# The last output chunk of a two-block kernel computed in two column groups

**Profile.** The page is one execution under the profiler, slowest core; times in us unless marked ns, Lnnn a source line. Parts: engine busy times, 40 slices in busy tenths (PEclk is TensorE's granted clock), DMA queues, the critical chain, the costliest instruction groups (busy, mean ns, idle before and its releaser), DMA issues.

```text
span 1437.6 us, 19794 instructions
## 1 busy us (share of the span) xinstructions
PE 1405.9 (98%) x6934; PEld 1175.3 (82%) x6934; DVE 1190.0 (83%) x1533; ACT 708.1 (49%) x1039; POOL 141.2 (10%) x233
## 2 busy tenths in 40 slices
PE   6999999999999999999999999999999999999996
PEld 4778888888888788888888888878888888888885
DVE  6899899888998889898878789988797877667566
ACT  5554434755435644444455553464345545465441
POOL 1111011003100001110011100010010002110000
PEclk9999999999999999999999999999999999999999
DMA  9999999888996899999977799589799688775762
GB/s 356 412 411 415 413 403 384 314 310 301 413 415 214 297 346 382 403 377 367 350 227 253 241 347 407 192 295 357 255 348 341 211 312 273 230 251 174 266 192 98
DMA packets 101624, 450.97 MB, mean 314 GB/s; under 512 B 11729, under 2 KB 16161, under 8 KB 77857
## 3 DMA queue, kind: packets, MB, share of 16 engines
q1 hardware_dynamic: 68690, 247.63, 48.2%
q0 software_dynamic: 25584, 185.63, 33.4%
q10 hardware_dynamic: 7264, 16.55, 3.1%
HBM read 447.62 MB, written 2.15 MB: 313 GB/s over the span
## 4 chain that ended last, share of the span: by engine, by line
PE 87%; DVE 5%; DMA 3%; issue 2%; ACT 1%; POOL 0%; DVEq 0%; SPq 0%; ACTq 0%
PE bank L879 16%; PE bank L881 16%; PE bank L880 16%; PE bank L862 15%; PE bank L860 8%; PE bank L814 3%; PE bank L816 3%; PE bank L815 3%; PE bank L1109 2%; DVE gw L1660 2%; DMA raw<-in_t_steps 2%; PE bank L1067 2%; DVE w_lo L1652 2%; PE bank L858 1%; PE bank L827 1%
## 5 line engine op out<-in xcount | busy, mean ns | idle before, releaser
L1190 ACT CAST w_hi<-raw 128x1024 fp32r<-128x1024 f32 x436 | 457.6, 1051 | 611.0 <-PE bank L881 286.8
L1635 DVE TENSOR_TENSOR w_lo<-raw,w_hi 128x1024 fp32r<-128x1024 f32 x360 | 438.5, 1225 | 176.4 <-ACT w_hi L1190 174.9
L1660 DVE CUSTOM_DVE_ANT_0 gw<-gw,c_act 128x2048 f32<-128x2048 f32 x176 | 402.3, 2287 | 0.2 <-DMA gw<-in_t_mod 0.2
L880 PE MATMUL bank<-w_lo,act_parts 128*128 128x512 f32 x1024 | 398.8, 389 | 0.0
L879 PE MATMUL bank<-w_hi,act_parts 128*128 128x512 f32 x960 | 386.5, 403 | 0.6 <-issue 0.5
L881 PE MATMUL bank<-w_hi,act_parts 128*128 128x512 f32 x960 | 375.0, 391 | 0.0
L862 PE MATMUL bank<-act_parts,w_hi 128*128 128x512 f32 x960 | 338.4, 395 | 0.0
L860 PE MATMUL bank<-act_parts,w_lo 128*128 128x256 f32 x1024 | 276.9, 281 | 0.0
L880 PEld LDWEIGHTS bank<-w_lo,act_parts 128*128 128x128 f32 x1024 | 192.6, 188 | 38.0
L862 PEld LDWEIGHTS bank<-act_parts,w_hi 128*128 128x128 f32 x960 | 180.1, 188 | 39.2
L881 PEld LDWEIGHTS bank<-w_hi,act_parts 128*128 128x128 f32 x960 | 180.2, 188 | 38.9
(11 more groups left out here) (197 smaller groups left out, 1073.7 us busy)
## 6 DMA issues: line engine op xcount, KB each, us to landing
raw<-in_t_steps SPq DMA_DIRECT2D x464, 512.0 KB, 6.5
gw<-in_t_mod POOLq DMA_DIRECT2D x96, 1024.0 KB, 8.2
gw<-in_t_ada POOLq DMA_DIRECT2D x48, 1024.0 KB, 8.4
gw<-in_t_kv_mod POOLq DMA_DIRECT2D x32, 1024.0 KB, 8.2
area<-gate_rows ACTq DMA_DIRECT2D x3, 1024.0 KB, 13.3
bias<-forget_sums ACTq DMA_DIRECT2D x16, 192.0 KB, 6.4
area<-in_ln_g ACTq DMA_DIRECT2D x2, 1024.0 KB, 8.1
area<-in_ln_b ACTq DMA_DIRECT2D x2, 1024.0 KB, 12.2
```

The costliest lines, as they stand in the source:

```text
L880: nc.tensor.matmul(dst, hi, w_lo[:, j % SLOTS, k], start=False, stop=False)
L1190: nc.scalar.copy(w_hi[:, b], raw[:, j % SLOTS]).then_inc(hi_ready, 1)
L1635: nc.vector.tensor_tensor(w_lo[:, j % SLOTS], raw[:, j % SLOTS], w_hi[:, j % LEAD].bitcast(F32), ALU.subtract).then_inc(lo_ready, 1)
L1660: nc.vector.tensor_tensor_reduce(out=w, in0=w, in1=c_act[:].rearrange("p (t n) -> p t n", t=TT), scale=1.0, scalar=0.0, op0=ALU.mult, op1= ...
```

**Old kernel.**

| what | before |
|---|---|
| time, median of 3 runs | 1442.14 us (1441.98 to 1442.36) |
| profiled execution: its time / span of its records | 1439.39 us / 1437.6 us |
| TensorE busy (matmul) | 1405.9 us, 98% of the span |
| VectorE busy | 1190.0 us, 83% |
| ScalarE busy | 708.1 us, 49% |
| granted TensorE clock, mean | 0.997 |
| chain of waits, share of TensorE | 87% |

**Reference program.**

```python
y = forgetting_attention(h, b_w_in[l - N_A], b_w_out[l - N_A], k_sh, v_sh, F_sh)
x = layer_norm(DN_ALPHA * x + gate[:, None] * y, ln_g[l], ln_b[l])

def layer_norm(x, g, b):
    xf = x.astype(jnp.float32)
    mu = jnp.mean(xf, axis=-1, keepdims=True)
    var = jnp.mean(jnp.square(xf - mu), axis=-1, keepdims=True)
    y = (xf - mu) * lax.rsqrt(var + EPS)
    return (y * g.astype(jnp.float32) + b.astype(jnp.float32)).astype(x.dtype)
```

**Change tried.** The second tile of the last chunk is computed in two passes over the 16 blocks: first columns 0 to 383, then columns 384 to 511. The second pass adds up in the bank of the first chunk's tile 0, which has been read by then. VectorE scales, adds and takes statistics for each of the two parts, so tile 1 has five groups of statistics. The output of tile 1 is normed at its end and stored in three pieces (1024, 512 and 512 columns) where there were two of 1024.

```diff
+LAST_COLS = 128
-        stats = sb("stats", [P, TT, 4, 6])
+        stats = sb("stats", [P, TT, 5, 6])
+        last_parts = ((0, slice(0, CHUNK)), (1, slice(0, CHUNK - LAST_COLS)), (1, slice(CHUNK - LAST_COLS, CHUNK)))
+        last_bank = acc_banks[0]
+        out_parts = [(0, 0, D // 2), (0, D // 2, D), (1, 0, D // 2), (1, D // 2, D - CHUNK), (1, D - CHUNK, D)]
...
-            for n in range(2 * TT):
-                tt, cols = n // 2, slice(n % 2 * D // 2, (n % 2 + 1) * D // 2)
+            for n, (tt, begin, end) in enumerate(out_parts):
                 sp.wait_ge(resid_ready, 2 * TT + n + 1)
-                sp.dma_start(out[0, tt * P:(tt + 1) * P, cols], resid[:, tt, cols]).then_inc(stored, 16)
-            sp.wait_ge(stored, 16 * 2 * TT)
+                sp.dma_start(out[0, tt * P:(tt + 1) * P, begin:end], resid[:, tt, begin:end]).then_inc(stored, 16)
+            sp.wait_ge(stored, 16 * len(out_parts))
...
-            def tile_products(c, j, k, tt, w=None):
+            def tile_products(c, j, k, tt, w=None, cols=slice(0, CHUNK)):
                 kt = STEP_KT * j + k
                 w = w_hi[:, j % LEAD] if w is None else w
-                dst = acc_banks[2 * c + tt][:]
+                dst = last_bank[:, cols] if cols.start else acc_banks[2 * c + tt][:, cols]
                 hi = act_hi[:, kt, tt * P:(tt + 1) * P]
                 lo = act_lo[:, kt, tt * P:(tt + 1) * P]
-                nc.tensor.matmul(dst, hi, w[:, k], start=(kt == 0), stop=False)
-                nc.tensor.matmul(dst, hi, w_lo[:, j % SLOTS, k], start=False, stop=False)
-                return nc.tensor.matmul(dst, lo, w[:, k], start=False, stop=(kt == KT - 1))
+                nc.tensor.matmul(dst, hi, w[:, k, cols], start=(kt == 0), stop=False)
+                nc.tensor.matmul(dst, hi, w_lo[:, j % SLOTS, k, cols], start=False, stop=False)
+                return nc.tensor.matmul(dst, lo, w[:, k, cols], start=False, stop=(kt == KT - 1))
...
                 pe.wait_ge(evacuated, evac_at(p))
-                for tt in range(TT):
+                for tt, cols in last_parts:
+                    if cols.start:
+                        pe.wait_ge(evacuated, evac_at(p) + TT)
                     for j in range(STEPS):
                         if tt == 0:
                             pe.wait_ge(lo_ready, PAIR_STEPS * p + STEPS + j + 1)
+                        w = early_hi[:, j] if j < LEAD else w_hi[:, j % LEAD]
                         for k in range(STEP_KT):
-                            last = tile_products(1, j, k, tt, early_hi[:, j] if j < LEAD else None)
-                        if tt == TT - 1:
+                            last = tile_products(1, j, k, tt, w, cols)
+                        if cols.stop == CHUNK and tt == TT - 1:
                             last.then_inc(half_used, 1)
-                    if tt == 0:
+                    if (tt, cols) != last_parts[-1]:
                         last.then_inc(tile_done, 1)
...
-                cols = slice(D - CHUNK, D)
-                for tt in range(TT):
-                    if tt == 0:
-                        dve.wait_ge(tile_done, 3)
+                for n, (tt, part) in enumerate(last_parts):
+                    cols = slice(D - CHUNK + part.start, D - CHUNK + part.stop)
+                    if n < len(last_parts) - 1:
+                        dve.wait_ge(tile_done, 3 + n)
                     else:
                         dve.wait_ge(half_used, PAIR_STEPS * PAIRS)
-                    nc.vector.tensor_tensor(side[:, tt], acc_banks[2 * c + tt][:], area[:, K, 0, cols], ALU.mult
-                                            ).then_inc(evacuated, 1)
+                    nc.vector.tensor_tensor(side[:, tt, part], (last_bank if part.start else acc_banks[2 * c + tt])[:, part], area[:, K, 0, cols],
+                                            ALU.mult).then_inc(evacuated, 1)
...
-                    nc.vector.bn_stats(stats[:, tt, 3], resid[:, tt, cols]).then_inc(measured, 1)
-                    dve.wait_ge(measured, TT + 8 + 6 + tt + 1)
-                    link(nc.vector.bn_aggr(moments[:, tt], stats[:, tt]))
+                    nc.vector.bn_stats(stats[:, tt, 3 + (part.start > 0)], resid[:, tt, cols]).then_inc(measured, 1)
+                    if part.stop < CHUNK:
+                        continue
+                    groups = 5 if part.start else 4
+                    dve.wait_ge(measured, TT + 8 + 6 + n + 1)
+                    link(nc.vector.bn_aggr(moments[:, tt], stats[:, tt, 0:groups]))
...
-                    for n, x in enumerate(half_row):
-                        dve.wait_ge(normed, 4 * TT + 2 * tt + n + 1)
-                        nc.vector.scalar_tensor_tensor(out=resid[:, tt, x], in0=resid[:, tt, x],
-                                                       scalar=rstd[:, tt:tt + 1], in1=shift[:, x],
+                    for begin, end in (b[1:] for b in out_parts if b[0] == tt):
+                        dve.wait_ge(normed, 4 * TT + 2 * tt + (1 if end <= D // 2 else 2))
+                        nc.vector.scalar_tensor_tensor(out=resid[:, tt, begin:end], in0=resid[:, tt, begin:end],
+                                                       scalar=rstd[:, tt:tt + 1], in1=shift[:, begin:end],
                                                        op0=ALU.mult, op1=ALU.add).then_inc(resid_ready, 1)
```

More of the change, by code:

```diff
@@ L1842, in last_pair @@
                         dve.wait_ge(half_used, PAIR_STEPS * PAIRS)
-                    nc.vector.tensor_tensor(side[:, tt], acc_banks[2 * c + tt][:], area[:, K, 0, cols], ALU.mult
-                                            ).then_inc(evacuated, 1)
-                    dve.wait_ge(evacuated, evac_at(p0) + 2 * c + tt + 1)
+                    nc.vector.tensor_tensor(side[:, tt, part], (last_bank if part.start else acc_banks[2 * c + tt])[:, part], area[:, K, 0, cols],
+                                            ALU.mult).then_inc(evacuated, 1)
@@ L1846, in last_pair @@
+                    dve.wait_ge(evacuated, evac_at(p0) + 2 * c + n + 1)
                     nc.vector.scalar_tensor_tensor(out=resid[:, tt, cols], in0=resid[:, tt, cols], scalar=DN_ALPHA,
-                                                   in1=side[:, tt], op0=ALU.mult, op1=ALU.add).then_inc(summed, 1)
-                    dve.wait_ge(summed, 8 * 2 + 6 + tt + 1)
-                    nc.vector.bn_stats(stats[:, tt, 3], resid[:, tt, cols]).then_inc(measured, 1)
-                    dve.wait_ge(measured, TT + 8 + 6 + tt + 1)
@@ L1851, in last_pair @@
-                    link(nc.vector.bn_aggr(moments[:, tt], stats[:, tt]))
+                                                   in1=side[:, tt, part], op0=ALU.mult, op1=ALU.add
+                                                   ).then_inc(summed, 1)
+                    dve.wait_ge(summed, 8 * 2 + 6 + n + 1)
+                    nc.vector.bn_stats(stats[:, tt, 3 + (part.start > 0)], resid[:, tt, cols]).then_inc(measured, 1)
+                    if part.stop < CHUNK:
+                        continue
@@ L2020, in spread_tile @@
                         dve.wait_ge(measured, TT + 6 + tt + 1)
-                        link(nc.vector.bn_aggr(moments[:, tt], stats[:, tt]))
+                        link(nc.vector.bn_aggr(moments[:, tt], stats[:, tt, 0:4]))
                         nc.vector.tensor_scalar(mean_sq[:, tt:tt + 1], moments[:, tt, 1:2], EPS, None, ALU.add
```

**Forecast.** TensorE's gapless products, then a short serial tail on VectorE and one store, set the end. Adding 2.6 us on TensorE and saving 1.8 us in the tail gave net +0.8 us: 1442.9 us, range 1440.0 to 1448.8.

**After the run.** The edit hardly moved the run time (+0.20%).

| what | before | after |
|---|---|---|
| time, median of 20 runs each | 1441.57 us (1440.28 to 1446.47) | 1444.53 us (1442.34 to 1448.26) |
| ratio after / before, 95% interval | | 1.0020 (1.0013 to 1.0026) |
| profiled execution: time / span | 1439.39 / 1437.6 us | 1448.26 / 1446.1 us |
| TensorE busy | 1405.9 us | 1414.0 us |

The kernel became slower by 0.2%, 3.0 us between the medians; the interval reaches from 1.9 to 3.7 us.

What follows compares the result with a forecast made beforehand.

Steps and rivals of the forecast that it cites:

- The sign: Whole kernel: 2.6 us added on TensorE against 1.8 us saved, net +0.8 us, so slightly slower.
- the main mechanism: Last tile on TensorE: 48 products become 48 of 384 and 48 of 128 columns, each with its own weight load.
- the likeliest single case: Whole kernel: 1442.9 us, no change by the bound; within 0.2% had chance 0.57.
- The price of a short product: Second pass on TensorE: 128 columns too short to cover their weight load, 0.11 us each, 5.3 us for 48.
- The rival of four times the time per column: 128-column products on TensorE: 0.225 us each, TensorE gains 8.1 us, kernel 1448.4 us; no separate chance given.
- The price per column: TensorE: 512 columns 0.225 us, 256 columns 0.112 us, so 384 columns 0.169 us, 8.1 us in all.
- The saving on VectorE: Tail's scaling, addition and statistics: each falls from 0.70 to about 0.23 us, 1.4 us saved.
- The saving at the store: Last store: half the bytes in its last transfer may save 0.4 us, less a little for one more operation.
- The whole tail: Behind the last product: VectorE and store savings together about 1.8 us.

**Why the prediction was right in direction and too small in size.**

The forecast was 1442.9 us, 0.8 us slower than before, called no change, with a range of 1440.0 to 1448.8 us. The kernel took 1444.53 us, 3.0 us slower in the medians (1.0020, interval 1.0013 to 1.0026). The sign, the main mechanism and the range held, and the likeliest single case was too low. The outcome lies right at the bound of 0.2% between no change, to which the forecast gave 0.57, and slower, to which it gave 0.40. That the range held owes something to its width: about half of what the forecast missed is not explained (below).

**The main cause.** Tile 1 of the last chunk is TensorE's last work, and each product has a weight load of its own that needs 0.112 us. A product of 512 columns (0.227 us apart) hides it, one of 128 columns cannot. Splitting 48 products into 48 of 384 columns (0.174 us each) and 48 of 128 columns (0.112 us each) made TensorE's work from the start of its first to the start of its last product 13.54 us long instead of 10.65: 2.89 us added on the path that sets the end, against 1.33 us by which the tail behind it became shorter. With the second pass made with a stationary operand of 64 tokens instead of 128 (half the rows of these columns left out), the moving columns unchanged, the short products came 0.060 us apart, and the kernel took 1441.35 us, level with before (0.9999, interval 0.9990 to 1.0008). With 64 moving columns instead of 128 they stayed 0.112 us apart, and the kernel was slower still: 1.0027 (1.0017 to 1.0037).

**The price of a short product: right.** The forecast took 0.11 us from transposes of 128 columns that came 0.109 us apart and read it as a weight load that is not covered. That was an estimate from another kind of product; the measured 0.112 us and the run with half the stationary operand show that price and reason were right. The rival of four times the time per column, 0.225 us and 1448.4 us, did not come.

**The price per column: a little low.** The forecast worked from shares in whole per cents: 8% of the span over 1024 products was taken as 0.112 us for 256 columns. A share printed as 8% can be anything from 7.5 to 8.5%, 0.105 to 0.119 us. Products of 256 columns that follow each other measured 0.120 us, those of 384 columns 0.174 and not 0.169. Counted as the forecast did, with the last product's own 0.112 or 0.227 us, TensorE's work grew by 2.8 us, where the forecast had 2.6; the 0.1 us by which the last product itself is shorter is part of the 1.33 us of the tail.

**The saving on VectorE: too high.** The three operations on the last columns were to fall from 0.70 to 0.23 us with 0.1 us fixed in each, for 1.4 us. (By that rule 128 columns take 0.25 us and not 0.23, 0.06 us less saved in all.) They came 0.33 us apart, with 0.73 us before. That is 0.40 us for 384 columns and leaves 0.19 us fixed in each: 1.20 us saved.

**The saving at the store: nearly nothing.** Half the bytes in the last transfer were to bring 0.4 us, less a little. The end of the span came only 0.17 us closer to the end of the norm, and the norm in one more piece took 0.13 us longer, so 0.04 us was left. The whole tail, counted as the forecast did, was 1.2 us shorter and not 1.8. With the last half in one store again and the products still split, the time from the first product of tile 1 to the end was 23.62 us against 23.60. The last wait for a transfer was 2.3 us with 256 KB and 2.4 us with 512 KB.

**A term that was missing.** The time of an execution less the span of its records rose from 1.80 to 2.17 us. With one transfer less it was 2.00 us, so 0.17 us go with the additional store. What makes the other 0.20 us was not isolated; 48 more TensorE products behind the last one of the kernel before leave it at 1.80 us.

**What stays open.** The records of the changed stretch give 2.89 - 1.33 = 1.56 us (1.33 us is the whole shortening of the tail, with the 0.1 us of the shorter last product in it), and 0.37 us lie outside of the records: 1.93 us, at the lower end of the interval of 1.9 to 3.7 us. The remaining 1.0 us up to the medians' difference of 3.0 is not explained. A longer program and a shifted tile did not show it: 48 products more behind the last one gave 0.9996 (0.9986 to 1.0005), a larger tile of statistics 1.0001 (0.9990 to 1.0012), an interval that still has room for 1.0 us. Runs of one kernel spread over 6 us, and single profiles differ mostly in their first 420 us, so chance can make up some of it. But in the means of their spans all five kernels with a split lie 0.3 to 1.3 us further above before than their last stretch says, and the two without a split 0.0 and 0.5 us less far; each of these numbers is uncertain by about 0.5 us. So the residue seems to go with the split and to arise ahead of the last stretch, and its cause is open.

**What to carry to other kernels.**

Splitting the last matmul group so that less work is left behind it adds weight loads to the path, and here it did not pay. Two pieces of 256 columns, which still cover their load, cost TensorE 0.74 us and left the time where it was within its uncertainty (1.0008, 0.9999 to 1.0016); pieces of 384 and 128 columns cost 2.89 us, against 1.33 us gained in the tail. Before splitting, take the distance from start to start of a piece of that size from the timeline, and not from a rounded share or from the duration of a record. When single executions spread more than the change can bring, compare the profiles only from the point where the programs begin to differ.

**What the runs showed of the hardware that was not expected.**

Distances from product to product at the full granted clock, 128 rows deep, type fp32r: 0.227 us for 512 moving columns, 0.203 for 448, 0.174 for 384, 0.120 for 256, 0.112 for 128 and 0.112 for 64, all with a stationary operand of 128 columns; 0.060 us for 128 moving columns with a stationary operand of 64. From 256 columns on 128 columns more cost 0.053 to 0.054 us and some 0.013 us stay over; 0.053 us is what 128 columns take at one per cycle of 2.4 GHz. Extrapolated down that line, 128 columns would be at 0.067 us, yet they reach 0.060 us when their weight load is halved, so the 0.013 us are no fixed price of every product.

The Trainium skill, "TensorE: Matmul & The Clock Gate", section "Back-to-back issue gap", names about 81 ns per product of 128 columns and 131 ns for 512 in a stream of weight loads and products. For the type of this kernel the traces give 112 and 227 ns, and the measurement decides.

A store of half the size ends hardly earlier: 2.3 us of waiting for 256 KB, 2.4 us for 512 KB; and with one store less the time outside of the records was 0.17 us shorter.

A short stop of TensorE can cost nearly twice its length: in the profiled execution after, a wait of 2.2 us was followed by products at the lower clock, 0.43 us apart instead of 0.227, which cost another 1.7 us.
